# Starting a layer's matrix-memory stage inside the last steps of its attention stage

## The diff under test

The memory stage is no block of its own any more. Its parts for each engine are functions that the attention's block calls. "early" runs pieces of chunk 0, and the first of chunk 1, between attention's steps 147 to 158 (EARLY_FROM = 147; the steps are counted from 0 to 159), "main" runs the rest after the last step. To that end the buffers of the memory stage are placed so that those of chunk 0 and 1 share no room with what attention still reads, the scores of chunks 0 and 1 and their turned keys go through one bank of PSUM (ps_y) in turn, the gate rows are summed through ps_m and from keep["work"], and the identity is kept. The memory stage's first loads are issued in portions, each waiting for the one before it (first_loads); the two broadcast carry rows (decay and m_prev) are loaded at the head of the last pair's part. w_out's load comes behind these portions. Both parts of the splitting of w_out come in main, and the first projection waits for each k's weights. The table for ScalarE's functions in attention is natural_log_exp_and_others, in the place of that of Exp. The cap on the widths of the exponentials that one step takes (WIDEST) is 3072 in the place of 2176. At attention's start, the wait for the values is gone, and the loads of gate rows for J = 2 and 3 come behind q, k and neg_f of tile 3 and the values' second half.

The diff, cut: mem's list of buffers, the parts that are only moved to another indentation, and lines with nothing on them are left out.

```diff
+EARLY_FROM = 147
...
         LAST_CHUNK = [m for m, chunk in enumerate(CHUNKS_OF) if chunk[-1]]
         assert len(CHUNKS_OF) == len(STEPS)
         INV_AT = 2
-        WIDEST = SEQ + P
+        WIDEST = 2 * BLOCK2
         USES = [use for n, J, kt in STEPS for use in
...
             EXPS.append(here)
         assert at == len(ROWS) and produced(-1) == QT
+        memory = fox["memory"]
+        ALL_STORED = [(y_stored[i], PAIRS * GROUPS // 2 * 16) for i in range(2)]
         @block.sync
         def _(sp):
+            first_loads, load_late, load_carry, load_again, memory_rest = memory["sync"](sp)
             sp.wait_ge(after["u_psum"], U_TILES + 2)
             load_fox_v(sp, scratch, fox, 0, 0)
-            sp.wait_ge(v_landed[0], 16)
             for c in range(2, GROUPS):
                 load_fox_q(sp, scratch, fox, 0, c)
                 load_fox_k(sp, scratch, fox, 0, c)
...
                     sp.wait_ge(after["stored"], (U_TILES + 2) * 16)
                 load_fox_neg_f(sp, scratch, fox, 0, c)
                 if c == 2:
-                    for J in range(1, GROUPS):
-                        load_fox_z(sp, scratch, fox, 0, J)
+                    sp.wait_ge(landed[c], FOX_LANDED)
+                    load_fox_z(sp, scratch, fox, 0, 1)
+            sp.wait_ge(landed[3], FOX_LANDED)
             load_fox_v(sp, scratch, fox, 1, 0)
+            for J in range(2, GROUPS):
+                load_fox_z(sp, scratch, fox, 0, J)
             def store_y(n, J):
                 sp.wait_ge(y_ready, group_index(n, J) + 1)
...
                         load_fox_neg_f(sp, scratch, fox, n + 1, c)
                     load_fox_q(sp, scratch, fox, n + 1, 3)
                 else:
+                    for name, buf in zip(("m_decay", "m_prev"), memory["carries"]):
+                        load_carry(name, buf)
+                    all_logits_of(n, 3)
+                    sp.wait_ge(diagonal_ready, PAIRS * GROUPS * (2 * QT - 1))
                     sp.wait_ge(t_psum, USE_OF["probs", n, 3, 0, 0])
+                    first_loads()
+                    sp.wait_ge(y_ready, group_index(n, 2) + 1)
+                    sp.wait_ge(y_stored[0], (group_index(n, 0) // 2 + 1) * 16)
+                    load_late(0, 0)
                     sp.dma_start(w_land[:, :, :], a["w_out"][0].rearrange("(k p) n -> p k n", p=P)).then_inc(w_landed, 16)
                 store_y(n, 2)
+                if not more:
+                    load_again(0, 2)
                 if more:
                     load_fox_z(sp, scratch, fox, n + 1, 2)
                     sp.wait_ge(pv_done, step_index(n, 3, TT // 2 - 1) + 1)
...
                     load_fox_z(sp, scratch, fox, n + 1, 3)
                     sp.wait_ge(pv_done, step_index(n, 3, TT - 1) + 1)
                     load_fox_v(sp, scratch, fox, 1, n + 1)
-            for i in range(2):
-                sp.wait_ge(y_stored[i], PAIRS * GROUPS // 2 * 16)
-            sp.wait_ge(w_landed, 16)
+            memory_rest(ALL_STORED)
         @block.gpsimd
         def _(pool):
...
                                            ).then_inc(diagonal_ready, 1)
             pool.wait_ge(after["stored"], (U_TILES + 2) * 16)
             pool.wait_ge(after["gates_stored"], 4 * 16)
+            pool.wait_ge(s_used, HP * len(CHUNKS_OF))
+            pool.wait_ge(t_psum, USE_OF["inverse", PAIRS - 1, GROUPS - 1, None, None] + 1)
+            memory["gpsimd"](pool)
         @block.tensor
         def _(pe):
...
                 for m in chunks:
                     scores(m)
+            memory_early, memory_rest = memory["tensor"](pe)
             fox["last_tile"]({4: lambda: first_scores(range(0, SLOTS)), 6: lambda: first_scores(range(SLOTS, produced(-1)))})
             pe.wait_ge(after["finished"], U_TILES + 3)
             turn(*STEPS[0])
             for s, step in enumerate(STEPS):
                 more = s + 1 < len(STEPS)
+                if s == EARLY_FROM:
+                    pe.wait_ge(s_used, HP * len(CHUNKS_OF))
+                memory_early(s)
                 new = share(s)
                 for m in new:
                     scores(m)
                 if more:
                     turn(*STEPS[s + 1])
                 product(s, *step)
+            pe.wait_ge(y_ready, PAIRS * GROUPS)
+            memory_rest()
         @block.vector
         def _(dve):
...
                     dve.wait_ge(y_stored[J % 2], group_index(n, J) // 2 * 16)
                 dve.tensor_mul(y_out[:, J % 2, :], ps_o[:, :], fox_z(fox, n, J)).then_inc(y_ready, 1)
+            memory_early, memory_rest = memory["vector"](dve)
             for m in range(produced(-1)):
                 logits(m)
             for i in range(2):
...
                     copies(s + 1)
                 if kt == INV_AT - 1:
                     gate(n, J)
+                memory_early(s)
             output(*STEPS[-1][:2])
+            memory_rest()
         @block.scalar
         def _(act):
-            act.preload_act_table(ACT.Exp)
+            act.preload_act_table_set("natural_log_exp_and_others")
+            memory_early, memory_rest = memory["scalar"](act)
             def exponential(n, J, r, h, width):
                 act.wait_ge(max_ready, rows_before(n, J) + r * HP + h + 1)
...
             act.preload_act_table(ACT.Sigmoid)
             for i in range(2):
                 fox["last_sigmoid"](i)
-            act.preload_act_table(ACT.Exp)
+            act.preload_act_table_set("natural_log_exp_and_others")
             copies(0)
             for s in range(len(STEPS)):
                 due = s + 1 < len(STEPS) and STEPS[s + 1][2] == 0
...
                 if not due:
                     for row in EXPS[s]:
                         exponential(*row)
-def memory_heads_and_output(nc, a, scratch, keep, w_land, out):
+                memory_early(s)
+            act.wait_ge(y_ready, PAIRS * GROUPS)
+            memory_rest(w_landed, ALL_STORED)
+def memory_buffers(nc):
...
+def memory_heads_and_output(nc, ctx, a, scratch, keep, w_land, out, mem):
...
+        def load_carry(name, buf):
+            sp.dma_start(buf[:, :, :], scratch[name].unsqueeze(0).broadcast_to([P, H, CHUNKS])).then_inc(rows_landed, 16)
+        def first_loads():
             sp.dma_start(to_turn[:, :, :], scratch["to_turn"]).then_inc(turn_landed, 16)
             load(0, 0)
-            for row, buf in (("m_decay", decay), ("m_prev", m_prev)):
-                sp.dma_start(buf[:, :, :], scratch[row].unsqueeze(0).broadcast_to([P, H, CHUNKS])
-                             ).then_inc(rows_landed, 16)
+            sp.wait_ge(landed[0], LOADS * 16)
+            sp.dma_start(gate_sums, scratch["gate"]).then_inc(gate_landed, 16)
+            sp.dma_start(gate[:, :], a["b_ada"][0:1, 2 * D_MODEL:].broadcast_to([P, D_MODEL])).then_inc(gate_landed, 16)
+            sp.wait_ge(gate_landed, 2 * 16)
             load(1, 1)
-            load_late(0, 0)
-            sp.dma_start(update[:, 0, :], scratch["gate"]).then_inc(gate_landed, 16)
-            sp.dma_start(gate[:, :], a["b_ada"][0:1, 2 * D_MODEL:].broadcast_to([P, D_MODEL])).then_inc(gate_landed, 16)
+            sp.wait_ge(landed[1], LOADS * 16)
+        def load_again(par, c):
+            sp.wait_ge(state_ready, c)
+            sp.wait_ge(hidden_ready, c)
+            load(par, c)
+        def reload_late(par, c):
+            sp.wait_ge(y_split, c - 1)
+            load_late(par, c)
+        def reload(par, c):
+            load_again(par, c)
+            reload_late(par, c)
+        def main(fox_stored):
             load_late(1, 1)
             for par in range(2):
                 load_x(par, par)
-            def reload(par, c):
-                sp.wait_ge(state_ready, c)
-                sp.wait_ge(hidden_ready, c)
-                load(par, c)
-                sp.wait_ge(y_split, c - 1)
-                load_late(par, c)
-            reload(0, 2)
+            for y_stored, count in fox_stored:
+                sp.wait_ge(y_stored, count)
+            reload_late(0, 2)
...
+        def keys(par, c=None):
+            if c is not None:
+                pe.wait_ge(scores_ready, c + 1)
+            for h in range(H):
+                ins = pe.transpose(bank(c, ps_k)[:, h, :], k_in[:, par, h, :], ident[:, :])
+            ins.then_inc(k_psum, 1)
...
+        def early(s):
+            if s == EARLY_FROM:
+                columns()
+            if s == EARLY_FROM + 1:
+                pe.wait_ge(cols_ready, 1)
+                score(0, 0, 0)
+            if s == EARLY_FROM + 3:
+                keys(0, 0)
+                gate_rows()
+            if s == EARLY_FROM + 5:
+                pe.wait_ge(gate_ready, 1)
+                products(0, 0)
+            if s == EARLY_FROM + 8:
+                turn(0)
+            if s == EARLY_FROM + 10:
+                pe.wait_ge(y_ready, 1)
+                score(1, 0, 1)
+            if s == EARLY_FROM + 11:
+                keys(1, 1)
+        def chunk_after(par, c, n, paced=False):
```

(159 more changed lines are left out.)

503 lines of the change are left out of this document (236 added, 267 removed).

## What the kernel has to compute

```python
h = rms_norm(x, norm_g[l]) * (1.0 + scale[:, None, :]) + shift[:, None, :]
u = h @ w_in[l]
...
h_m = mlstm_chunkwise(mq, mk, mv, ig, lf)
h_m = jax.nn.sigmoid(m_o.astype(f32)).reshape(B, S, M_HEADS, M_DH) * h_m
y_m = head_layer_norm(h_m, mlstm_norm_g[l]).astype(x.dtype) * jax.nn.silu(m_z)
...
h_f = forgetting_attention(fq, fk, fv, logf)
y_f = h_f.reshape(B, S, F_W).astype(x.dtype) * jax.nn.silu(f_z)
y = jnp.concatenate([y_m, y_f], axis=-1) @ w_out[l]
x = x + gate[:, None, :] * y
```

## The kernel as it stood

| | before |
|---|---|
| median of 3 runs | 1640.73 us (1640.01 to 1643.1) |
| profiled execution, its own time | 1641.57 us |
| span of its profile | 1639.8 us |
| TensorE busy | 1542.9 us (94%) |
| VectorE busy | 815.6 us (50%) |
| ScalarE busy | 527.6 us (32%) |
| GpSimd busy | 173.7 us (11%) |
| last product of attention begins | 1349.80 us |
| first product of memory chunk 1 begins | 1390.09 us |

### Profiler output for the unedited kernel

How to read it: one execution, slowest core, us unless ns; L and a number is a source line. 1 busy time by engine, 2 the same in 40 slices (tenths; PEclk the granted TensorE clock), 3 DMA queues, 4 the chain that set the end, 5 groups by cost and what they waited for, 6 DMA issues and landing times. The chain is left out here.

```text
span 1639.8 us, 21893 instructions
## 1 busy us (share of the span) xinstructions
PE 1542.9 (94%) x8105; PEld 1167.4 (71%) x8105; DVE 815.6 (50%) x1823; ACT 527.6 (32%) x775; POOL 173.7 (11%) x239
## 2 busy tenths in 40 slices
PE   1889999999999999999999889999999994999998
PEld 1668778788878888888888655555555543888886
DVE  5644554412222235544221476766767735776774
ACT  3643233110010012221001456565665633222220
POOL 1000000010100000000000312103121000221221
PEclk8799999999999999999999999999999996999999
DMA  8311332414323121122222534123161036677661
GB/s 335 129 31 64 128 112 80 154 58 97 89 70 120 67 74 64 64 77 103 77 77 86 170 79 141 52 58 136 48 172 46 8 116 187 161 187 181 194 183 63
DMA packets 136043, 177.87 MB, mean 108 GB/s; under 512 B 8572, under 2 KB 102920, under 8 KB 129368
## 3 DMA queue, kind: packets, MB, share of 16 engines
q1 hardware_dynamic: 128512, 129.75, 27.0%
q0 software_dynamic: 7472, 47.36, 7.7%
HBM read 116.93 MB, written 60.16 MB: 108 GB/s over the span
## 5 line engine op out<-in xcount | busy, mean ns | idle before, releaser
L662 PE MATMUL a_ps_u<-a_h_hi,w_in_hi 128*128 128x512 f32 x1120 | 443.2, 396 | 0.9 <-DVEq L487 0.9
L662 PE MATMUL a_ps_u<-a_h_lo,w_in_hi 128*128 128x512 f32 x1120 | 441.6, 394 | 0.0
L662 PE MATMUL a_ps_u<-a_h_hi,w_in_lo 128*128 128x512 f32 x1120 | 307.8, 394 | 0.0
L662 PEld LDWEIGHTS a_ps_u<-a_h_hi,w_in_hi 128*128 128x128 f32 x1120 | 210.6, 188 | 48.2 <-issue 3.2
L662 PEld LDWEIGHTS a_ps_u<-a_h_lo,w_in_hi 128*128 128x128 f32 x1120 | 210.6, 188 | 43.6
L662 PEld LDWEIGHTS a_ps_u<-a_h_hi,w_in_lo 128*128 128x128 f32 x1120 | 206.7, 188 | 44.6
L794 ACT ACTIVATE u_copy<-a_ps_u 128x2048 f32<-128x2048 f32 x28 | 52.8, 1886 | 340.6 <-PE a_ps_u L662 340.6
L409 DVE CAST w_in_hi<-w_in_land 128x1024 fp32r<-128x1024 f32 x36 | 24.9, 692 | 232.9 <-PE a_ps_u L662 165.7
L1371 ACT ACTIVATE f_probs_t<-f_ps_t 128x512 f32<-128x512 f32 (+1 forms) x128 | 65.3, 548 | 97.0 <-PE f_ps_t L1223 96.7
L530 DVE COPY stage<-a_ps_u 128x2048 f32<-128x2048 f32 x12 | 27.5, 2290 | 128.7 <-PE a_ps_u L692 128.7
L1672 PE MATMUL m_ps_out<-m_w_hi,w_in_hi 128*128 128x512 f32 x256 | 85.3, 409 | 2.0 <-DVE m_update L1798 2.0
(11 more groups left out here) (274 smaller groups left out, 2374.1 us busy)
## 6 DMA issues: line engine op xcount, KB each, us to landing
scratch_arrays<-stage POOLq DMA_DIRECT2D x27, 1024.0 KB, 4.1
w_in_land<-in_w_in SPq DMA_DIRECT2D x36, 512.0 KB, 5.6
scratch_qkT<-stage POOLq DMA_DIRECT2D x8, 2048.0 KB, 7.6
w_in_land<-scratch_arrays SPq DMA_DIRECT2D x32, 256.0 KB, 4.8
m_x_in<-in_x SPq DMA_DIRECT2D x16, 512.0 KB, 4.6
out<-m_result SPq DMA_DIRECT2D x15, 512.0 KB, 3.0
a_ada_rows<-in_w_ada SPq DMA_DIRECT2D x3, 2048.0 KB, 12.1
u_copy<-in_x SPq DMA_DIRECT2D x4, 1024.0 KB, 6.1
```

What stands on the lines that cost most here:

```text
L662: ins = pe.matmul(ps_u[:, par, b, :], w[:, k, :], h[:, k, cols], start=(k == 0 and i < 2 * len(blocks) and h is h_hi), stop=(k == KT - 1 a ...
```

## A guess before measuring

The prediction saw the loss in the 39.85 us hand-over, mostly waiting, with TensorE busy 14.63 us. Replacing it by about 20.5 us, plus 2 us at attention's start, gave 1640.7 - 21.4, about 1619 us (1607 to 1630 in 8 of 10).

## On the chip

The kernel now needs 1.0% less time.

The changed kernel takes 1623.76 us (median of 4, 1620.72 to 1628.87) beside 1640.64 us of the kernel before (1640.01 to 1643.1): a ratio of 0.9896, 95% interval 0.9881 to 0.991, so 16.9 us faster. The profiled execution took 1623.4 us, its span is 1621.7 us.

What follows compares the result with a forecast made beforehand.

Steps and rivals of the forecast that it cites:

- The main cause: Hand-over from attention to memory stage: chunk 0 runs inside attention's last thirteen steps, replacing 39.85 us, 19 us gained.
- Attention gets 14 us longer: Attention's end: 9 us of chunk 0's TensorE work moves in, plus 5 us allowed for TensorE waits on VectorE's blocks.
- 5 us of waiting in front of chunk 1's turn: After attention: 9.2 us splitting weights and some 8 us vector work, TensorE arriving after about 13 us; 5 us waiting.
- the hand-over cost 20.5 us: Between attention and chunk 1: 9 + 5 + 1.5 + 5, about 20.5 us, in place of 39.85 us.
- At attention's start 2 us: Attention's start: the 5.1 us wait for a row shrinks as gate loads step behind; 2 us counted.
- ScalarE's backlog: Attention's start: ACT's backlog limits the gain from the shorter 5.1 us row wait to 2 us.
- The terms forecast, 19.35 and 2 us: Whole kernel: gains at the hand-over and at attention's start, 21.4 us taken off 1640.7 us.
- The strongest way to be slower: Attention's last thirteen steps each wait 3 to 4 us, 45 us in all, ending near 1650 us; slower: 0.03.

## Review

### Why the prediction was right, and where it was not

The forecast was 1619 us; the kernel takes 1623.8 us, where it took 1640.6. The direction and the main mechanism were right; the price of the waits in the hand-over and the cause of the gain at attention's start were not. "Hand-over" is the part from the output of attention's last query group but one to the end of the kernel, and all figures by stretch are of one profiled execution each.

**The main cause: chunk 0 of the memory stage is computed between attention's last steps. Right.** Before, 39.8 us lay between attention's last output and the first product of chunk 1, with TensorE busy for 14.6 us of them; now it is 0.75 us. The hand-over fell from 318.8 to 308.5 us, because TensorE is idle for 20.0 us of it in place of 31.3. With chunk 0's computation put back behind attention, its loads left early, the kernel took 1631.8 us (ratio to the kernel before 0.9935, interval 0.9915 to 0.9956, where the change has 0.9881 to 0.991) and the hand-over 318.5 us. Five profiled kernels with the overlap have 303.3 to 309.7 us there, three without it 318.1 to 318.8. What the early loads bring by themselves no run shows: with them and without the overlap the gap was 9.6 us shorter than before, but the splitting of the output weights, 10.2 us on VectorE, moved behind it, and the stretch after it grew by 9.3 us.

**Attention gets 14 us longer, 9 us of TensorE's work and 5 us of waits. About right.** The last query group grew from 29.2 to 45.7 us: TensorE's busy time by 9.3 us, its waits by 7.2 us, of which 2.7 us were for chunk 1's scores and 2.5 us for chunk 0's loads.

**After attention the split of the output weights puts 5 us of waiting in front of chunk 1's turn. Right in the waits, short by the clock.** The turn is TensorE's transposition of chunk 1's normalised heads. (The forecast's own figures, 9.2 and 8 us of work less 13 us, give 4.2 us and not 5.) TensorE waited 2.7 us for chunk 2's loads and 3.3 us for the turn, 6.0 us. With one eighth of the output weights loaded the first wait went and the second grew to 5.5 us. So VectorE's chain, 9.2 us of splitting and then the chunk's work, sets how long TensorE waits in all, and the 4 MB of the load only put part of it elsewhere. But the stretch from chunk 1's first product to the end grew by 12.4 us, from 249.7 to 262.1. The other 6.4 us were missing in the sum: in the first 30 us of chunk 1 the mean granted clock is 0.77 where it was 1.00; 0.50 is the lower level, 1.2 GHz. TensorE had stood idle before each fall: 2.7 us for chunk 1's scores, still inside attention, 2.7 us for chunk 2's loads, 3.3 us for the turn. The Trainium skill, on the page "TensorE: Matmul & The Clock Gate" in its section "Part 1: The HAM clock gate (the "warmup" mystery)", puts it as "the default state is throttled, and activity releases the throttle"; the trace agrees, with a clock of 0.64 from 1360 to 1365 us, where TensorE is busy all the time but was so for only 3.0 of the 5 us before.

Counting each wait as its length and nothing more was the step that failed. The forecast let the hand-over cost 20.5 us in place of the gap and gain 19; it cost 29.6 us and gained 10.3. TensorE's busy time there should have fallen by 5.6 us, chunk 0's 14.6 us at a mixed clock becoming 9 at the full one, and it rose by 1.1. How much the clock takes scatters: with the old cap on the exponentials, a constant that acts elsewhere, the changed kernel had waits of 3.3 and 3.3 us after attention, a mean clock of 0.94 in the 30 us from chunk 1's first product, 256.7 us from there to the end, and the hand-over gave 15.5 us.

**At attention's start 2 us, from the order of the loads. Wrong in the cause and short in the size.** The stretch from attention's first turned tile to the output of its third query group fell from 85.7 to 80.0 us. With the old order of the loads it took 78.7 us and the kernel 1623.2 us, so the order brings nothing that can be measured. The cause is one line that the forecast passed over, the cap on the widths of the exponentials that a step takes, raised from 2176 to 3072 columns. With the old cap the changed kernel took 1627.3 us and 85.4 us in that stretch; with the new cap alone the kernel before took 1636.0 us (ratio 0.9965) and 80.0 us. The wait of TensorE ahead of the third query group is 4.2 us with the old cap and 0.6 us with the new one. The forecast named ScalarE's backlog and did not ask which line makes it. One exponential of 1536 columns took 1.56 us. The Trainium skill, "ScalarE: Activation LUTs", section "What ACT_TABLE_LOAD costs", has about (N + 335)/1.2 ns for an activation of N columns whose bias is read from a tile with one number per partition; for 1536 columns that makes an estimate of 1559 ns. The trace agrees.

**The sum.** The terms forecast, 19.35 and 2 us, made 21.4 us; measured are 16.9 us. The cap alone gives 5.7 us by its ratio (0.9965, interval 0.9953 to 0.9978) and the rest alone 14.6 us (0.9911, interval 0.9886 to 0.9935). Their sum is above the 16.9 us of both, by less than the intervals leave open. The clock took more than the forecast had, the cap gave what it had not counted, and that the total lies within 5 us of the forecast is in part luck.

**The strongest way to be slower** was that small pieces of memory work hold up the copies of attention, 3 to 4 us in each of thirteen steps. It did not come: TensorE waited 1.4 us in all for VectorE's copies there.

### What to carry to other kernels

A serial chain of small operations is hidden by giving its engines something else between its links. Having its data ready is not enough: with the loads early and the chain behind attention it still took 30.3 us for 14.7 us of TensorE's work, and computing it between attention's steps brought 6 to 9 us of whole time more. Work that filled such a gap, here the splitting of the output weights, goes somewhere when the gap closes; look for the wait that it makes there. Price each remaining wait of TensorE with what follows it too, since the clock can be at the lower level for some time afterwards. And in a change of many lines, ask of every constant in the diff which wait of the profile it can end: here one number gave 5.7 us in the kernel before, and took 3.6 us of waiting out of the changed one.

### What the runs showed of the hardware that was not expected

- The same code lost time to the clock in different places from one execution to the next. The last query group took 45.7 us in the changed kernel and 49.0 us in the one with the old order of attention's first loads, with waits of the same length to 0.4 us and a mean granted clock of 0.98 and 0.89; the stretch from chunk 1's first product on took 262.1 and 256.9 us, and there the second had no wait for chunk 2's loads. The hand-over's sum is 308.5 and 306.7 us. A single stretch of one profile is no measure of a change there; the sum is a better one, and it too scatters over 6.4 us in the five profiles of this kernel and its variants with the overlap. The changed kernel's own four times spread over 8.2 us, those of the kernel before beside it over 3.1 us, but on another chip over 9.0 us in eight.
- SyncE's issue of two loads of 256 KB right behind the 4 MB of w_out took 7.95 us; with only one eighth of w_out ahead of them it took 1.01 us. The size of that load is not all of it: with all first loads issued at once, the same kind of issue took 4.13 us ahead of w_out's load. The row with one eighth of w_out:

```profile
1347.74 1.01 SPq L1562 DMA_DIRECT2D w_in_land<-scratch_arrays  x2
```

  Attention's last store sits on the same queue and was issued at 1361.88 us, 3 us after its output began; ScalarE waited for it until 1370.6 us to make the last two high parts. A load that nobody needs yet can so hold up a small transfer behind it. What it cost here was too little to measure: with one eighth of w_out the hand-over took 307.9 us, beside 308.5.
